# Adaptive-norm strips of the first layer cut by kind instead of by chunk pair

## The diff under test

The four strips are cut another way: scale of chunks 0 to 3, shift of chunks 0 to 3, scale of chunks 4 to 7, shift of chunks 4 to 7. A strip's half is one transfer of rows of 2 KB instead of two of rows of 1 KB. Strips 0 and 1 are both loaded ahead of the gate weights, and coefficients and `h` are made for four chunks at a time. The order of the gate product, of ScalarE's copies and of VectorE's weight remainders follows.

```diff
--- before.py
+++ after.py
@@ -138,7 +138,7 @@
 
 def H_AT(norm, half, k):
 
-    return 16 * norm + (8 * half + k if norm else 4 * (k // 2) + 2 * half + k % 2)
+    return 16 * norm + (8 * half + k if norm else 8 * (k // 4) + 4 * half + k % 4)
 
 
 V_VAL, V_WR, V_WC, V_MLP0 = 10, 18, 34, 50
@@ -163,6 +163,7 @@
 N_MOD = 96
 SH1, SC1, G1, SH2, SC2, G2 = (8 * s for s in range(6))
 MOD1 = 48
+PRE_AT = (SC1, SH1, SC1 + 4, SH1 + 4)
 
 
 M_HEADS, M_MLP = 4, (MOD1 - N_PRE) // 2
@@ -501,21 +502,19 @@
                 if j == 3:
                     sp.wait_ge(pre_strips, 1)
                 for part in range(2):
-                    for s in range(2):
-                        c0 = s * D + 2 * j * P
-                        sp.dma_start(pre_w[:, j % 3, 4 * part:4 * part + 4, 2 * s * P:2 * (s + 1) * P],
-                                     ada_w[0, 512 * part:512 * part + 512, c0:c0 + 2 * P]
-                                     .rearrange("(k p) n -> p k n", p=P)).then_inc(pre_in[j][part], 16)
+                    sp.dma_start(pre_w[:, j % 3, 4 * part:4 * part + 4, :],
+                                 ada_w[0, 512 * part:512 * part + 512, PRE_AT[j] * P:(PRE_AT[j] + 4) * P]
+                                 .rearrange("(k p) n -> p k n", p=P)).then_inc(pre_in[j][part], 16)
 
             for tile in range(NT):
                 load_x(tile)
             gate_tiles = [k8(even_w_in[0], CONV + 256 * t) for t in range(2)]
+            load_pre(0)
+            load_pre(1)
             for j in range(2):
-                load_pre(j)
                 for t in range(2):
                     load_tile(T_GATE + t, gate_tiles[t], (j,))
-            load_pre(2)
-            load_pre(3)
+                load_pre(2 + j)
             sp.dma_start(const[:, C_PF:], shape_const[:, C_PF:]).then_inc(tables_in, 16)
             load_tile(2, k8(even_w_in[0], 0))
             load_tile(3, k8(even_w_in[0], 256))
@@ -826,7 +825,7 @@
                     pe.wait_ge(pre_turn, j)
                 for k in range(KC):
                     if k % 4 == 0:
-                        pe.wait_ge(pre_in[j][k // 4], 32)
+                        pe.wait_ge(pre_in[j][k // 4], 16)
                     by_lane = pre_w[:, j % 3, k, :].rearrange("p (b q r) -> p q b r", q=4, r=32)
                     for q in range(4):
                         last = nc.tensor.matmul(ps[32 * q:32 * q + 32, B_ADA, 0:P], siluc[:, k, :],
@@ -863,26 +862,19 @@
                 first_sums(tile)
             pe.wait_ge(siluc_ready, 1)
             pre_strip(0)
-            gate_step((0, 1), (0, 1))
-            gate_step((2, 3), (0, 1))
             pre_strip(1)
-            gate_step((4, 5), (0, 1))
-            gate_step((6,), (0, 1))
-            gate_step((0, 1), (2, 3))
-            gate_step((2, 3), (2, 3))
+            gate_step((0, 1), range(4))
+            gate_step((2, 3), range(4))
             pre_strip(2)
-            gate_step((4, 5), (2, 3))
-            gate_step((6,), (2, 3))
-            gate_step((0, 1), (4, 5))
-            gate_step((2, 3), (4, 5))
+            gate_step((4, 5), range(4))
+            gate_step((6,), range(4))
             pre_strip(3)
-            gate_step((4, 5), (4, 5))
-            gate_step((6,), (4, 5))
-            gate_step((0, 1), (6, 7))
-            gate_step((2, 3), (6, 7))
-            gate_step((4, 5), (6, 7))
+            for k in (4, 6):
+                gate_step((0, 1), (k, k + 1))
+                gate_step((2, 3), (k, k + 1))
+            gate_step((4, 5), range(4, KC))
             strips(0)
-            gate_step((6,), (6, 7))
+            gate_step((6,), range(4, KC))
             gate_step((7,), range(KC))
             strips(1)
             for t in (2, 3):
@@ -1361,17 +1353,15 @@
             for half in range(2):
                 act.wait_ge(rstd_full, half + 1)
                 nc.scalar.activation(rstd[:, half, :], ps[:, 5 + half, 0:HALF], ACT.Copy).then_inc(rstd_held, 1)
+            hi(0, 0, (0, 1))
             split(T_GATE, None, (0,))
-            hi(0, 0, (0, 1))
+            hi(0, 0, (2, 3))
             split(T_GATE + 1, None, (0,))
-            hi(0, 1, (0, 1))
-            hi(0, 0, (2, 3))
+            hi(0, 1, range(4))
             split(T_GATE, None, (1,))
-            hi(0, 1, (2, 3))
             split(T_GATE + 1, None, (1,))
-            for k in (4, 6):
-                for half in range(2):
-                    hi(0, half, (k, k + 1))
+            hi(0, 0, range(4, KC))
+            hi(0, 1, range(4, KC))
 
             def gate_out(n):
                 half, ch = n // 4, n % 4
@@ -1876,15 +1866,15 @@
                 reciprocal_std(norm, 1)
                 h_half(norm, 1)
 
-            def first_coefficients(j):
-
-                dve.wait_ge(pre_mod, j + 1)
-                ks = slice(2 * j, 2 * j + 2)
-                g = vecT[:, 0, R_NORM + 2 * j:R_NORM + 2 * j + 2]
-                nc.vector.scalar_tensor_tensor(out=coef[:, 0, ks], in0=modT[:, SC1 + 2 * j:SC1 + 2 * j + 2, :], scalar=1.0,
-                                               in1=g[:, :, None].to_broadcast([P, 2, 2]), op0=ALU.add,
+            def first_coefficients(part):
+
+                dve.wait_ge(pre_mod, 2 * part + 1)
+                ks = slice(4 * part, 4 * part + 4)
+                g = vecT[:, 0, R_NORM + 4 * part:R_NORM + 4 * part + 4]
+                nc.vector.scalar_tensor_tensor(out=coef[:, 0, ks], in0=modT[:, SC1 + 4 * part:SC1 + 4 * part + 4, :], scalar=1.0,
+                                               in1=g[:, :, None].to_broadcast([P, 4, 2]), op0=ALU.add,
                                                op1=ALU.mult).then_inc(pre_coef, 1)
-                dve.wait_ge(pre_coef, j + 1)
+                dve.wait_ge(pre_coef, part + 1)
 
             def coefficients(norm):
 
@@ -1907,10 +1897,9 @@
                 dve.wait_ge(pre_strips, j + 1)
                 nc.vector.transpose(adaT[:, j % 2, :], ps[:, B_ADA, 0:P]).then_inc(pre_turn, 1)
                 dve.wait_ge(pre_turn, j + 1)
-                out = modT[:, 0:16, :].rearrange("p (s k) c -> p s k c", s=2)[:, :, 2 * j:2 * j + 2, :]
-                bias = vecT[:, 1, 0:16].rearrange("p (s k) -> p s k", s=2)[:, :, 2 * j:2 * j + 2, None]
-                nc.vector.tensor_tensor(out, adaT[:, j % 2, :].rearrange("p (s k c) -> p s k c", s=2, c=32)[..., 0:2],
-                                        bias.to_broadcast([P, 2, 2, 2]), ALU.add).then_inc(pre_mod, 1)
+                m0 = PRE_AT[j]
+                nc.vector.tensor_tensor(modT[:, m0:m0 + 4, :], adaT[:, j % 2, :].rearrange("p (b c) -> p b c", c=32)[:, :, 0:2],
+                                        vecT[:, 1, m0:m0 + 4, None].to_broadcast([P, 4, 2]), ALU.add).then_inc(pre_mod, 1)
 
             def modulation(block):
 
@@ -1953,22 +1942,21 @@
             for n in range(8, 10):
                 x_copy(n)
             first_rstd(1, 3, NT)
-            for j in range(4):
-                pre_bias(j)
-                first_coefficients(j)
+            for part in range(2):
+                pre_bias(2 * part)
+                first_coefficients(part)
+                pre_bias(2 * part + 1)
+                dve.wait_ge(pre_mod, 2 * part + 2)
                 for half in range(2):
                     dve.wait_ge(rstd_held, half + 1)
-                    if j == 0 and half == 0:
-                        weight_lo(T_GATE, (0,))
-                    for k in (2 * j, 2 * j + 1):
+                    for k in range(4 * part, 4 * part + 4):
                         h_value(0, half, k)
-                        if k % 2:
+                        if k % 4:
                             h_lo(0, half, k - 1)
-                    h_lo(0, half, 2 * j + 1)
-                    if j == 0 and half == 0:
-                        weight_lo(T_GATE + 1, (0,))
-                    if j == 1:
-                        weight_lo(T_GATE + half, (1,))
+                    h_lo(0, half, 4 * part + 3)
+                    if part == 0:
+                        weight_lo(T_GATE, (half,))
+                        weight_lo(T_GATE + 1, (half,))
             for a_, b_ in ((0, PAD), (PAD + LAT, 2 * PAD + LAT), (ZW - PAD, ZW)):
                 last = nc.vector.memset(zp[:, :, a_:b_], 0.0)
             last.then_inc(set_up, 1)
```

## The computation

```python
m = jax.nn.silu(cond) @ ada_w[layer] + ada_b[layer]          # 6 x 1024: sh1, sc1, g1, sh2, sc2, g2
h = rmsnorm(x, norm_g[layer, 0]) * (1 + sc1) + sh1
...
u_val, u_gate, q, k, v, g = jnp.split(h @ w_in, idx, axis=-1)
z = u_val * jax.nn.sigmoid(u_gate)
```

## Baseline

| | |
|---|---|
| time, median of 3 runs | 1612.75 us (1611.69 to 1612.82) |
| the profiled execution's own time | 1611.69 us |
| span of its trace | 1609.9 us |
| TensorE busy | 1566.7 us, 97% |
| VectorE, ScalarE, GpSimd busy | 61%, 39%, 31% |
| chain that ended last | TensorE 88%, VectorE 8%, ScalarE 2%, DMA 1% |

### Its profile

How to read it: one execution, slowest core, us unless ns; L and a number is a source line. 1 busy time by engine, 2 the same in 40 slices (tenths; PEclk the granted TensorE clock), 3 DMA queues, 4 the chain that set the end, 5 groups by cost and what they waited for, 6 DMA issues and landing times.

```text
span 1609.9 us, 28154 instructions
## 1 busy us (share of the span) xinstructions
PE 1566.7 (97%) x11682; PEld 1490.3 (93%) x11682; DVE 985.4 (61%) x1816; ACT 624.9 (39%) x1149; POOL 496.9 (31%) x358
## 2 busy tenths in 40 slices
PE   7999999989999999999999998999999999999997
PEld 7999999979999999999999897557999999999997
DVE  5357687755774755555556785662584765656555
ACT  5323332334432344234424535452442344433443
POOL 0223313314342343233324352001333343224331
PEclk9999999999999999999999999999999999999999
DMA  9543333313243344344433122001222223223211
GB/s 330 195 150 120 125 112 106 99 53 104 81 152 111 119 131 145 102 147 126 144 125 104 57 73 69 1 1 52 68 73 71 66 80 92 66 79 89 83 53 79
DMA packets 133407, 162.18 MB, mean 101 GB/s; under 512 B 4640, under 2 KB 108064, under 8 KB 133280
## 3 DMA queue, kind: packets, MB, share of 16 engines
q1 hardware_dynamic: 132048, 159.34, 31.0%
q10 hardware_dynamic: 1232, 1.05, 0.2%
HBM read 156.44 MB, written 3.93 MB: 100 GB/s over the span
## 4 chain that ended last, share of the span: by engine, by line
PE 88%; DVE 8%; ACT 2%; DMA 1%; issue 1%; SPq 1%; POOL 0%; DVEq 0%; ACTq 0%
PE ps L638 58%; PE ps L1066 18%; PE ps L755 3%; PE ps L1240 2%; DVE ps L1840 1%; PE ps L855 1%; PE ps L1205 1%; DVE hL L1851 1%; PE ps L908 1%; DVE amx L2415 1%; PE ps L941 1%; DVE ps L1830 1%; PE ps L1219 1%; DMA raw<-in_even_w_in 1%; DVE fL L2217 1%
## 5 line engine op out<-in xcount | busy, mean ns | idle before, releaser
L1767 POOL TENSOR_TENSOR wL<-raw,wH 128x512 fp32r<-128x512 f32 x220 | 323.2, 1495 | 791.6 <-ACT wH L1279 631.2
L638 PE MATMUL ps<-fH,wH 128*128 128x320 f32 x1024 | 319.4, 312 | 2.6 <-DVE fL L2217 2.6
L638 PE MATMUL ps<-fL,wH 128*128 128x320 f32 x1024 | 316.9, 309 | 0.0
L638 PE MATMUL ps<-fH,wL 128*128 128x320 f32 x1024 | 316.8, 309 | 0.0
L1801 DVE SCALAR_TENSOR_TENSOR xT<-ps,modT,xT 128x192 f32<-128x192 f32 (+1 forms) x456 | 183.2, 434 | 194.9 <-PE ps L638 193.0
L1767 POOL TENSOR_TENSOR wL<-raw_high,wH 128x512 fp32r<-128x512 f32 x124 | 164.8, 1355 | 287.8 <-ACT wH L1291 210.4
L638 PE MATMUL ps<-hH,wH 128*128 128x320 f32 x704 | 222.1, 315 | 1.3 <-POOL wL L1767 0.9
L638 PE MATMUL ps<-hH,wL 128*128 128x320 f32 x704 | 218.4, 310 | 0.0
L638 PE MATMUL ps<-hL,wH 128*128 128x320 f32 x704 | 218.4, 310 | 0.0
L638 PEld LDWEIGHTS ps<-fH,wH 128*128 128x128 f32 x1024 | 192.8, 188 | 6.5 <-DVE fL L2217 3.5
L638 PEld LDWEIGHTS ps<-fL,wH 128*128 128x128 f32 x1024 | 192.9, 188 | 0.1
(11 more groups left out here) (252 smaller groups left out, 3028.3 us busy)
## 6 DMA issues: line engine op xcount, KB each, us to landing
ada<-in_ada_w SPq DMA_DIRECT2D x40, 1024.0 KB, 5.2
raw<-in_mlp_w SPq DMA_DIRECT2D x64, 512.0 KB, 3.7
raw_high<-in_mlp_w SPq DMA_DIRECT2D x64, 512.0 KB, 3.8
raw<-in_even_w_in SPq DMA_DIRECT2D x28, 512.0 KB, 6.2
pre_w<-in_ada_w SPq DMA_DIRECT2D x16, 512.0 KB, 9.1
raw<-in_odd_w_qkv SPq DMA_DIRECT2D x10, 512.0 KB, 3.5
raw<-in_even_w_out SPq DMA_DIRECT2D x8, 512.0 KB, 3.6
raw<-in_odd_w_o SPq DMA_DIRECT2D x6, 512.0 KB, 3.5
```

Of the source, the lines that this page charges most:

```text
L638: last = nc.tensor.matmul(ps[:, bank, 0:width], a_, b_, start=(k == 0 and p_ == 0), stop=(k == nk - 1 and p_ == 2))
L1767: last = nc.gpsimd.tensor_tensor(wL[:, at % 4, cs], raw(t)[:, j, cs], wH[:, at % 4, cs].bitcast(F32), ALU.subtract)
```

## Timing with the edit

Change in run time: +0.61%.

The changed kernel takes 1622.31 us (median of 5 runs, 1620.68 to 1623.45) against 1612.75 us before (5 runs, 1611.52 to 1613.52): ratio 1.0061, 95% interval 1.0046 to 1.0076. It is slower by 9.6 us, 0.6%; I had forecast 1618.2 us, with 1621.4 us as the upper end of the range.

A forecast was written before the change was run, and what follows sets the result against it. Up to the first value tile, transfers bound the start of the gate products and TensorE what follows. Terms +6.4 -1.9 +2.3 -0.4 = +6.4 us, put at +5.5 for overlaps: 1618.2 us, range 1615.2 to 1621.4.

The forecast's parts named there:

- Later first gate matmul, +6.4 us: Head: strip 1 lands at 22.2 us, chunks and a weight remainder follow; first gate matmul moves from 23.1 to 29.5 us.
- strip 1's own products: Head, before the chunks: strip 1 lands at 22.2 us; strip 1 and its turn end at about 24.
- Strip 1 out of the packed stretch, -1.9 us: Gate stage on TensorE: strip 1's 1.93 us leaves the packed stretch, -1.9 us.
- The gap behind strip 3, +2.3 us: TensorE before chunk 4: no independent work left, so turn, bias, value, high and low part stand as a gap, +2.3 us.
- More matmuls over the transfer of a later strip, -0.4 us: Gate stage: twelve matmuls instead of six behind the first later strip cover its transfer, -0.4 us.
- Some of it may go in overlaps: Whole sum of the head's terms: +6.4 us lowered to +5.5 us for possible overlaps.
- The way to the other side: Head: wider rows land both strips by 21 us, full clock saves 2.4 us, gap closes: 1612.4 us; faster given 0.05.

## Review

### Why the change made it slower, and where the forecast fell short

**The main cause.** Before the change the first gate matmul needed one strip (2.1 MB) and one gate weight half, and ran at 23.08 us. With scale and shift in separate strips, every chunk of `h` needs two strips, 4.2 MB, and the first gate matmul ran at 32.22 us. TensorE was busy for only 1.0 us of the stretch from 25 to 30 us, and it has next to no slack later (97% busy over the span): the value tile behind the gate stage started 9.73 us later, and the time rose by 9.6 us. Loading strip 1 ahead of the gate weights in the kernel before, with everything else left as it was, moved the first gate matmul by 7.65 us and the time by 7.5 us. Putting the gate weights back ahead of strip 1 in the changed kernel did not mend it (start at 31.00 us, 1618.28 us), since strip 1 then landed 2.5 us later and is needed all the same. So the new cut with the old order of loads, and the old cut with the new order, each cost 7.7 to 7.9 us at the start; they do not add up, as either way both strips, 4.2 MB, land ahead of the first gate matmul.

**Step by step.** The forecast was slower, at 1618.2 us (+5.5); it came to +9.6, beyond the range. Its way was right and its size was not.

- *Later first gate matmul, +6.4 us: mis-sized, it was +9.1.* Of the 2.7 us missed, 1.9 lie in the landing of strip 1, forecast for 22.2 us and seen at 24.06. The rate was right (387 GB/s seen, 390 forecast). The error was to let the strip land as soon as the bytes queued up to its end could have moved: 7.95 MB had moved when the strip landed, of which only 7.08 MB stood up to its end, so 0.87 MB of later requests had moved before its last bytes did. Strip 0 of the kernel before shows the same on a smaller scale: 5.33 MB (0.44 up to 4.5 us, then 379 GB/s) had moved at 17.39 us, when strip 0 was in and its last products began, with 4.99 MB standing up to its end. With the same order of loads, the kernel with strips 2 and 3 one step earlier had strip 1 in at 23.42 us, so some 0.6 of the 1.9 us can change from one execution to the next. The Trainium skill, "DMA: Bandwidth & Descriptors", section "Two DMAs through the same engine are not ordered", says that nothing orders transfers across the 16 engines, and that the data has landed once the full semaphore increment has arrived; the 0.87 MB agree with that.
- *The same term, strip 1's own products.* The other 0.85 us stand between the landing and the chunks: the 32 small matmuls of the strip's second half took 1.98 us, where those of its first half, at 20.31 us, took 1.08 at full clock. In between TensorE had waited 2.71 us, and the granted clock was 0.50 from 25 to 30 us, the lower level of 1.2 GHz. I had seen that clock for the gate matmuls, but not for the strip ahead of them.
- *Strip 1 out of the packed stretch, -1.9 us: right,* as 64 strip matmuls still take 1.89 to 1.93 us there.
- *The gap behind strip 3, +2.3 us: right, at 2.53, but not all of its cost.* What the forecast left out is that slow matmuls follow the gap. From 40 us up to the end of the gap the granted clock is 1.00; the 5 us behind it have 0.66, and from 54.2 to 57.4 us a matmul takes 0.27 us instead of 0.15. The 72 matmuls there take 12.33 us, 1.75 more than at 0.147 us each. Starting strips 2 and 3 one gate step earlier removed gap and slow stretch together: 108 matmuls in 16.04 us at a granted 1.00, stage shorter by 4.0 us, time 1617.85 us. The Trainium skill, "TensorE: Matmul & The Clock Gate", Part 1, calls the throttled clock the default state, which activity releases; the 0.66 behind this gap agrees.
- *More matmuls over the transfer of a later strip, -0.4 us: right in kind.* The wait of 0.5 us for the second later strip is gone from the trace.
- *"Some of it may go in overlaps", 6.4 cut to 5.5: wrong.* The terms added to 6.4 us, and I took 0.9 off without a row. The late start came through in full: in the kernel before with only its loads reordered, +7.65 us at the first gate matmul became +7.72 us at the value tile.

**The sum, as measured.** The start gave +9.14 us. The stage behind it grew from 40.50 to 41.09 us, +0.59: strip 1 gone -1.93, gap +2.53, slow matmuls behind the gap +1.75, and -1.76 for the rest. Of that rest, 0.83 us are TensorE's short waits in the stage before, and 0.27 us a cheaper slow start (48 matmuls in 9.45 us, 2.39 over the full pace, where it was 2.66). The last 0.7 us I can't assign to single rows. I had forecast the terms behind the start to cancel, and they nearly did, but by luck: the 1.75 us of slow matmuls that I left out met 1.76 us of savings, most of which I had not counted either.

**The way to the other side** that I named was that wider rows land both strips by 21 us and the strip's products hold the clock up. Neither came: 24.06 us, and a granted 0.50 after it. Its 1612.4 us does not follow from my own terms either: a landing 1.2 us earlier, no gap and 2.4 us saved leave 1613.3 us. What stays open is whether another size of transfer would land strip 1 nearer to its place in the queue; that was not tried.

### What to carry to other kernels

When a product starts the path, count the bytes that must be in before its first matmul, not the transfers saved: a cut that makes the first chunk need two blocks instead of one costs the wait for the second block in full where TensorE has no slack later (here 9.1 us at the start and 9.7 at the value tile). Take the landing of a transfer from the bytes moved when a like transfer landed, since some of what stands behind it in the queue moves before it ends (here 0.87 MB). And let no step that others wait for stand directly before its users in TensorE's order: put independent matmuls between, as here the gap cost its own 2.53 us and then 1.75 us of slow matmuls behind it.

### What was not expected of the hardware

A TensorE wait of 2.53 us inside an otherwise packed stretch, with 64 small strip matmuls before it, was followed by matmuls at 0.27 us instead of 0.147 (granted clock 1.00 in the gap, 0.66 in the 5 us behind it). The changed kernel with the gate weights ahead of strip 1 has a wait as long, 2.52 us, and the same 12.33 us for those 72 matmuls; with strips 2 and 3 one step earlier there is no wait, and 108 matmuls ran at 0.149 us each.
